# Squares of the residual tiles beside the products, and state readings between the levels of an inverse

## The diff under test

A residual projection squares each tile of `x` on ScalarE once it has been added up; VectorE adds up the squares in SBUF, except in the channel mixer, where TensorE sums all eight. The sum stays in PSUM bank 3. The consumer's block takes mean, root and reciprocal. Only the first norm keeps a block for its squares. The output is stored in four pieces. The readings of the HGRN states are made in groups of four, six of the eight groups between the levels, into a bank of their own, and `first` has two banks in place of three.

```diff
-def rms_norm(core, x, weight, out):
+def sum_squares(core, x, squares):
...
+class Squares:
+    def __init__(self, core, x, squares, total):
+        self.core, self.x, self.squares, self.total = core, x, squares, total
+        self.made0, self.squared0, self.added0 = core.residual_made.at, core.residual_squared.at, core.squares_added.at
+    def square(self, act, k):
+        act.wait_ge(self.core.residual_made.sem, self.made0 + k + 1)
+        self.core.residual_squared.inc(act.activation(self.squares[:, k, :], self.x[:, k, :], ACT.Square))
+    def add(self, dve, k):
+        core = self.core
+        dve.wait_ge(core.residual_squared.sem, self.squared0 + k + 1)
+        if k > 1:
+            dve.wait_ge(core.squares_added.sem, self.added0 + k - 1)
+        core.squares_added.inc(dve.tensor_tensor(self.squares[:, 0, :], self.squares[:, 0, :], self.squares[:, k, :],
+                                                 ALU.add))
+    def total_of_added(self, pe):
+        core = self.core
+        core.square_total = self.total
+        pe.wait_ge(core.squares_added.sem, self.added0 + KC - 2)
+        pe.matmul(self.total[:, 0:T], core.ones, self.squares[:, 0, :], start=True, stop=False)
+        pe.wait_ge(core.residual_squared.sem, self.squared0 + KC)
+        core.squares_summed.inc(pe.matmul(self.total[:, 0:T], core.ones, self.squares[:, KC - 1, :], start=False, stop=True))
+    def total_of_each(self, pe):
+        core = self.core
+        core.square_total = self.total
+        for k in range(KC):
+            pe.wait_ge(core.residual_squared.sem, self.squared0 + k + 1)
+            last = pe.matmul(self.total[:, 0:T], core.ones, self.squares[:, k, :], start=k == 0, stop=k == KC - 1)
+        core.squares_summed.inc(last)
 class Norm:
...
-    def __init__(self, core, x, weight, out, squares, root, hi=None, lo=None):
+    def __init__(self, core, x, weight, out, root, hi=None, lo=None):
...
-            half = KC // 2
-                def _(act):
-                    for k in range(half):
-                        core.act_done.inc(act.activation(squares[:, k, :], x[:, k, :], ACT.Square))
-                    act.wait_ge(core.dve_done.sem, dve0 + half + 1)
-                    core.act_done.inc(act.activation(root, root, ACT.Sqrt))
...
-                @block.vector
-                def _(dve):
-                    for k in range(half, KC):
-                        core.dve_done.inc(dve.tensor_tensor(squares[:, k, :], x[:, k, :], x[:, k, :], ALU.mult))
-                    dve.wait_ge(core.pe_done.sem, pe0 + 1)
-                    core.dve_done.inc(dve.tensor_scalar(root, total[:, 0:T], 1.0 / D_MODEL, RMS_EPS, ALU.mult, ALU.add))
         self.scaled0, self.hi0, self.pool0, self.dve0 = (core.norm_scaled.at, core.norm_hi.at, core.norm_lo_pool.at,
...
     def scale(self, dve):
         core = self.core
-        dve.wait_ge(core.act_done.sem, self.rooted)
-        dve.wait_ge(core.dve_done.sem, core.dve_done.inc(dve.reciprocal(self.root, self.root)))
+        dve.wait_ge(core.squares_summed.sem, self.summed)
+        core.root_begun.inc(dve.tensor_scalar(self.root, self.total[:, 0:T], 1.0 / D_MODEL, RMS_EPS, ALU.mult, ALU.add))
+        dve.wait_ge(core.rooted.sem, self.rooted0 + 1)
+        core.root_begun.inc(dve.reciprocal(self.root, self.root))
+        dve.wait_ge(core.root_begun.sem, self.begun0 + 2)
         for k in range(KC):
             core.norm_scaled.inc(dve.scalar_tensor_tensor(self.out[:, k, :], self.x[:, k, :], self.weight[:, k:k + 1],
                                                           self.root, ALU.mult, ALU.mult))
...
+    def take_root(self, act):
+        act.wait_ge(self.core.root_begun.sem, self.begun0 + 1)
+        self.core.rooted.inc(act.activation(self.root, self.root, ACT.Sqrt))
...
-def project(core, first, n, rhs_hi, rhs_lo, dst, parts=1, residual=False, beside=None, ahead=True):
+def project_residual(core, first, n, rhs_hi, rhs_lo, x, squares):
...
+                        pe.wait_ge(core.residual_made.sem, made0 + m - RING + 1)
+                    ring.products(pe, banks[m % RING][:, 0:T], first + m,
+                                  [(rhs_hi[:, k, :], rhs_lo[:, k, :]) for k in range(KC)],
+                                  [slice(k * P, (k + 1) * P) for k in range(KC)], start=True,
+                                  stop=True).then_inc(ring.multiplied, 1)
+                sums.total_of_added(pe)
             @block.scalar
             def _(act):
                 ring.make_hi(act, first + RING)
                 for m in range(n):
...
-        core.tile_evicted.at += n
+                    if m < n - 1:
+                        ring.make_hi(act, first + m + RING + 1)
+                    sums.square(act, m)
+                ring.make_hi(act, end + RING)
...
+            def _(dve):
+                for m in range(n):
+                    dve.wait_ge(ring.multiplied, first + m + 1)
+                    core.residual_made.inc(dve.tensor_tensor(x[:, m, :], banks[m % RING][:, 0:T], x[:, m, :], ALU.add))
+                    if m >= 2:
+                        sums.add(dve, m - 1)
...
         flat = acts.rearrange("p j t -> p (j t)")
         room = Room(flat)
-        norm = Norm(core, x, norm_w, room.take([P, KC, T]), room.take([P, KC, T]), room.take([P, T]), h_hi, h_lo)
+        norm = Norm(core, x, norm_w, room.take([P, KC, T]), room.take([P, T]), h_hi, h_lo)
...
+                squares.total_of_each(pe)
...
+                norm.take_root(act)
                 ring.make_hi(act, first + 1)
                 norm.make_hi(act)
                 ring.make_hi(act, first + RING)
...
-                    ring.make_hi(act, down + j + RING + 1)
+                    if j < KEYS - 1:
+                        ring.make_hi(act, down + j + RING + 1)
                     if j + RING < KEYS:
                         make_gated_hi(j + RING)
+                for d in range(KC):
+                    squares.square(act, d)
+                ring.make_hi(act, end + RING)
...
-                    dve.tensor_tensor(x[:, d, :], sums[d][:, 0:T], x[:, d, :], ALU.add)
+                    core.residual_made.inc(dve.tensor_tensor(x[:, d, :], sums[d][:, 0:T], x[:, d, :], ALU.add))
...
-        first = core.banks(ctx, "first", 3)
+        first = core.banks(ctx, "first", 2)
         second = core.banks(ctx, "second", 4)
         (beside,) = core.banks(ctx, "spread", 1)
+        (reading,) = core.banks(ctx, "reads", 1)
         names = ("part_made", "first_made", "first_copied", "second_made", "added", "states_decayed", "spread_made",
                  "spread_used", "updated", "read_made", "logf_begun", "logf_made")
...
+                def read(n):
+                    pe.wait_ge(sem("updated"), past("updated", n + 1))
+                    for s in range(4 * n, 4 * n + 4):
+                        last = pe.matmul(reading[:, s:s + 1], states[:, s // DEC, s % DEC, :],
+                                         q[:, s // DEC, s % DEC:s % DEC + 1], start=True, stop=True)
+                    return last
...
                         n = 4 * level + g
                         if level:
                             pe.wait_ge(sem("added"), past("added", (level - 1) * 8 + 2 * g + 2))
-                        if n >= 3:
-                            pe.wait_ge(sem("first_copied"), past("first_copied", n - 2))
+                        if n >= 2:
+                            pe.wait_ge(sem("first_copied"), past("first_copied", n - 1))
                         for c in range(4 * g, 4 * g + 4):
-                            last = pe.matmul(first[n % 3][:, (c % 4) * P:(c % 4 + 1) * P], part[:, level % 2, c, :],
+                            last = pe.matmul(first[n % 2][:, (c % 4) * P:(c % 4 + 1) * P], part[:, level % 2, c, :],
                                              tu[:, c, 0, :], start=True, stop=True)
...
-                            spread(2 * (level - 1) + g // 2)
-                pe.wait_ge(sem("updated"), past("updated", SPREADS))
-                for s in range(HGRN_TILES * DEC):
-                    last = pe.matmul(beside[:, s:s + 1], states[:, s // DEC, s % DEC, :],
-                                     q[:, s // DEC, s % DEC:s % DEC + 1], start=True, stop=True)
-                inc("read_made", last)
+                            n = 2 * (level - 1) + g // 2
+                            spread(n)
+                            if n >= 2:
+                                read(n - 2)
+                read(SPREADS - 2)
+                inc("read_made", read(SPREADS - 1))
             @block.scalar
             def _(act):
...
-                        inc("first_copied", act.copy(product[:, g, :], first[(level * 4 + g) % 3][:, :]))
+                        inc("first_copied", act.copy(product[:, g, :], first[(level * 4 + g) % 2][:, :]))
...
...
-                normed = Norm(core, x, norm, h, room.take([P, KC, T]), room.take([P, T]), h_hi, h_lo)
+                sum_squares(core, x, room.take([P, KC, T]))
```

(103 more changed lines are left out.)

## The computation

```python
h = rms_norm(x, w['norm_mix'][i])        # x * rsqrt(mean(x * x) + eps) * weight
...                                      # layer 0: RWKV-7 beside HGRN2; layer 1: Mamba-2
x = x + mix
x = x + peer_ffn(rms_norm(x, w['norm_ffn'][i]), ...)   # product keys, 16384 experts of one neuron
...
y = rms_norm(x, w['norm_final'])
```

## Where the time went without the edit

| quantity | value |
|---|---|
| time, median of 3 runs | 2532.32 us (2531.22 to 2532.73) |
| profiled execution, own time | 2530.99 us |
| profiled execution, span from first to last instruction | 2529.2 us |
| TensorE busy | 2347.5 us, 93% of the span |
| VectorE busy | 1711.5 us, 68% |
| GpSimd busy | 1668.3 us, 66% |
| ScalarE busy | 1106.7 us, 44% |
| mean granted TensorE clock | 0.955 of full speed |

### Its profile

How to read it: one execution, slowest core, us unless ns; L and a number is a source line. 1 busy time by engine, 2 the same in 40 slices (tenths; PEclk the granted TensorE clock), 3 DMA queues, 4 the chain that set the end, 5 groups by cost and what they waited for, 6 DMA issues and landing times. The chain is left out here.

```text
span 2529.2 us, 46381 instructions
## 1 busy us (share of the span) xinstructions
PE 2347.5 (93%) x19048; PEld 2231.8 (88%) x19048; DVE 1711.5 (68%) x2777; ACT 1106.7 (44%) x1877; POOL 1668.3 (66%) x716
## 2 busy tenths in 40 slices
PE   6977878999999999999979875899999999999998
PEld 5957857999999999999969832889999999999997
DVE  4776452795677368888869276259767762888887
ACT  4512233455554444444436421334555544444443
POOL 5704015687666788888858544757866668888885
PEclk9978888999999999999989987999999999999999
DMA  4410003455444555555535442345544445555553
GB/s 156 157 44 34 34 31 130 138 181 165 143 143 144 167 183 183 180 180 183 180 104 182 164 150 108 109 144 166 177 149 143 143 150 184 181 179 183 182 178 124
DMA packets 101794, 370.27 MB, mean 146 GB/s; under 512 B 15344, under 2 KB 15696, under 8 KB 98256
## 3 DMA queue, kind: packets, MB, share of 16 engines
q1 hardware_dynamic: 101584, 367.30, 45.1%
HBM read 352.67 MB, written 14.58 MB: 145 GB/s over the span
## 5 line engine op out<-in xcount | busy, mean ns | idle before, releaser
L307 POOL TENSOR_TENSOR weights_halves<-weights_raw,weights_halves 128x1024 fp32r<-128x1024 f32 x638 | 1541.1, 2418 | 567.6 <-ACT weights_halves L299 567.2
L299 ACT CAST weights_halves<-weights_raw 128x1024 fp32r<-128x1024 f32 x638 | 670.2, 1051 | 945.5 <-PE peer L330 480.3
L818 DVE TENSOR_TENSOR gated<-acts,gated 128x264 fp32r<-128x264 f32 x256 | 615.9, 2407 | 127.0 <-ACT gated L705 127.0
L330 PE MATMUL peer<-ffn_in_hi,weights_halves 128*128 128x264 f32 x4608 | 651.1, 288 | 10.8 <-ACT ffn_in_hi L223 10.8
L330 PEld LDWEIGHTS peer<-ffn_in_hi,weights_halves 128*128 128x128 f32 x4608 | 591.1, 189 | 17.9 <-issue 12.4
L316 PE MATMUL peer<-gated,weights_halves 128*128 128x264 f32 x2048 | 583.2, 285 | 0.0
L314 PE MATMUL peer<-gated,weights_halves 128*128 128x264 f32 x2048 | 581.2, 284 | 0.0
L315 PE MATMUL peer<-gated,weights_halves 128*128 128x264 f32 x2048 | 579.9, 283 | 0.0
L315 PEld LDWEIGHTS peer<-gated,weights_halves 128*128 128x128 f32 x2048 | 386.0, 188 | 0.0
L314 PEld LDWEIGHTS peer<-gated,weights_halves 128*128 128x128 f32 x2048 | 385.4, 188 | 0.0
L316 PEld LDWEIGHTS peer<-gated,weights_halves 128*128 128x128 f32 x2048 | 384.3, 188 | 0.0
(11 more groups left out here) (463 smaller groups left out, 2376.4 us busy)
## 6 DMA issues: line engine op xcount, KB each, us to landing
weights_raw<-in_up SPq DMA_DIRECT2D x256, 512.0 KB, 3.5
weights_raw<-in_down SPq DMA_DIRECT2D x256, 512.0 KB, 3.5
weights_raw<-in_ssm_w_in SPq DMA_DIRECT2D x40, 512.0 KB, 3.5
weights_raw<-in_w_q SPq DMA_DIRECT2D x32, 512.0 KB, 3.5
weights_raw<-in_ab_w_in SPq DMA_DIRECT2D x30, 512.0 KB, 3.5
weights_raw<-in_ssm_w_out SPq DMA_DIRECT2D x16, 512.0 KB, 3.5
states<-in_ssm_in SPq DMA_DIRECT2D x8, 1024.0 KB, 6.9
ssm_sample<-states SPq DMA_DIRECT2D x8, 1024.0 KB, 4.8
```

The costliest lines, as they stand in the source:

```text
L299: act.copy(self.halves[:, 0, slot, :], self.raw[:, slot, :]).then_inc(self.hi_made, 1)
L307: pool.tensor_tensor(self.halves[:, 1, slot, :], self.raw[:, slot, :], self.halves[:, 0, slot, :].bitcast(F32), ALU.subtract).then_inc(sel ...
L330: ins = pe.matmul(out, self.halves[:, half, n % RING, at], both[side], start=start and half == 0 and side == 0 and k == 0, stop=stop and h ...
L818: core.gated_lo.inc(dve.tensor_tensor(a_lo[:, j % RING, :], acts[:, j, :], a_hi[:, j % RING, :].bitcast(F32), ALU.subtract))
```

## Forecast, written ahead of the run

The prediction took a chain between two large products, with TensorE mostly standing still, to bound the kernel around the change. Norms and store sum to 17.3 us, readings add 6: together 23 us, so 2509 us, range 2502 to 2518.

## Measured

Faster: a run takes 0.98% less time than it did.

| quantity | before | after |
|---|---|---|
| time, median | 2531.77 us (4 runs, 2531.07 to 2532.73) | 2507.66 us (4 runs, 2504.34 to 2509.66) |
| ratio to before, 95% interval | | 0.9902 (0.989 to 0.9914) |
| profiled execution, own time | 2530.99 us | 2508.94 us |
| its span | 2529.2 us | 2507.1 us |

The kernel became faster by 24.1 us, 1.0%. The two profiled spans differ by 22.1 us, as the profiled execution before was 0.8 us faster than its median and the one after 1.3 us slower. The table cuts them at events that both traces show: the first product of a stage, the last addition to `x`, the final reciprocal. It lists what each stretch took.

What follows compares the result with a forecast made beforehand.

Steps and rivals of the forecast that it cites:

- The inner norms: Three norms between stages: with squares made beside the preceding product, they give back 5.6, 4.2 and 4.2 us.
- the block's end: At the inner norms: the last square stands ahead of the ring's last cast on ScalarE, ending the block 0.9 us later.
- the old price: Squares' start to reciprocal before the change: 8.4 us at one inner norm, 7 us assumed for each of the other two.
- the 1.9 us that table load and root should take: In the consumer's block: ScalarE's table load, 1.28 us, and the root together take about 1.9 us before the reciprocal.
- The final norm: Norm behind the last product: no such cast there, but the sum ends the block later; gain 2.7 us.
- the estimate that its sum ends the block about 0.9 us later: At the final norm: only the last tile's add, square and sum remain behind the last product, costing about 0.9 us.
- The store in four pieces: Output store at the end, which waited for all eight tiles: in four pieces its last part is shorter, gaining 1.5 us.
- The first norm: Norm at the start: keeps its squares, gets the table load behind the block's border and loses 0.9 us.
- The readings: In the inverse: 48 passes moved between levels cost some 5.8 us instead of 9.5; with the last update's wait, 6 us gained.
- The feared cost of two banks: Strongest way to slower: first products wait for copies, 0.9 us in 18 groups, 16 us; 2540 us in all; chance slower 0.03.

## Afterwards

### Why the prediction was right, and which terms were mis-sized

The prediction said 2509 us, between 2502 and 2518, from 23 us gained; measured were 2507.66 us and 24.1 us. The main cause is that TensorE stands still for a shorter time at the four norms behind the first: squares and sum were in a block of their own, and now most of them run beside products. With the norms and the store changed alone the kernel took 2514.92 us, 16.8 us less than before; some 2.2 us of this are the store. The rest is the state readings, moved between the levels of the inverse, where TensorE ran at the higher clock: with the readings moved alone the kernel took 2523.05 us, 8.7 us less by the times and 7.3 us less in their own stretch of the traces (81.28 to 74.01 us). Point by point:

- **The inner norms, 5.6 + 4.2 + 4.2 us forecast, 6.7 + 4.8 + 5.3 us in the traces.** The mechanism was right: the reciprocal came 6.9 to 8.4 us behind the block's border before, and comes 0.9 to 1.8 us behind it now, while the block's end moved back by 0.7 us, for which 0.9 was put down. The forecast took the old price from the trace as a whole; a part of it was TensorE's clock: ahead of the first channel mixer the 16 passes of the sum took 6.70 us at a granted clock of 0.56, at the final norm 3.83 us at 1.00. Ahead of Mamba-2 the stretch stays long, 15.8 us, because ten DMA issues stand in a block of their own behind the sum (1273.59 to 1279.40 in the kernel after); neither the forecast nor the change touches it. The mis-sized term was the 1.9 us that table load and root should take at each norm. Ahead of both channel mixers there is no table load, and the reciprocal begins 0.92 us behind the start of the mean at both: the table that ScalarE had loaded last served the root too. A load taken from one norm's rows was written into the sum for all. The Trainium skill (ScalarE: Activation LUTs, section "Table sets: the hidden batching unit") says that tables are loaded as sets of functions, not one by one; this trace agrees: ahead of both channel mixers square and root followed one another without a load.
- **The final norm, 2.7 us forecast, 0.7 us in the traces.** The step that failed is the estimate that its sum ends the block about 0.9 us later: it was 3.1 us. The forecast left only the last tile's share of the sum behind the last product; in the channel mixer all eight squares are summed there, 16 passes in 3.72 us, and at the final norm no cast of a coming tile hides them. With seven of the eight products left out, the reciprocal came 4.01 us after the last product instead of 5.88, so 1.9 us of this are those seven; the rest is the addition and the square of the last tile and its own product.
- **The store in four pieces, 1.5 us forecast, 2.2 us in the traces**: from the reciprocal to the end 7.63 us in place of 9.79.
- **The first norm, 0.9 us lost by the forecast, 1.2 us by the two traces**: the table load now stands behind the block's border, as forecast. The size is not settled: in the four traces with the new norms the first product began 0.6 to 2.2 us later than before.
- **The readings, 6 us forecast, 7.2 us in the trace.** The price was rightly taken from other products between the levels, but a little too high: it was put at 0.12 us a pass and was 0.10 (eight passes in 0.81 us), which is about 1 us over 48 passes. Why a pass is cheaper there is the granted clock, 1.00: alone behind the levels the first 11 passes also took 0.11 us each at 1.00, and 52 later ones 0.21 us at 0.50. The feared cost of two banks was small: the four groups of first products took 3.76 us in a level of the kernel after (260.00 to 263.76) and 3.57 in one of before (243.74 to 247.31), and in no level more than 0.2 us longer than before. With the readings put back behind the levels and all else changed, the stretch was 81.27 us again, so the norms have no share in it.
- **What the forecast did not have**: Mamba-2, of which the change touches only the output projection, took 4.2 us more in the profiled execution, 335.5 us in place of 331.4. Of this, 2.9 us lie ahead of the first product of its scan (134.9 us in place of 132.0), where TensorE waited 3.4 us at a stretch for VectorE's convolution, behind casts and subtractions that split numbers into bf16 parts and were held while GpSimd ran. With the same Mamba-2 code, the kernel with the norms and the store changed alone and the one without seven of the eight products in the channel mixers' sums waited 0.5 us there, and both took 131.0 us to the scan. With the remainders of these splits in PSUM, not SBUF, the hold on them was gone, and the way to the scan took 130.2 us. Each kernel was profiled once, so whether the changed kernel always meets the hold is not shown. What follows from the scan on took 197.9 to 202.5 us in the six traces; this scatter was not traced.

The terms as measured add up to 25.6 us (6.73 + 4.77 + 5.26 + 0.69 + 2.16 - 1.22 + 7.19), the whole to 22.1 us in the traces; the difference is the 4.2 us of that stage, less 0.7 us in small changes of others. So the close agreement of 2509 and 2507.66 us is in part luck, from errors of both signs: the final norm and Mamba-2 took 2 and 4 us, and the other norms, the store and the readings gave some 4 us more than was put down.

### What to carry to other kernels

Work that must follow a product but needs only finished tiles belongs beside the products of the tiles behind; what counts then is only the last tile's chain, and this must be followed to the event that ends the block, once for every place, since a cast may hide a sum in one place and nothing hides it in another. A table load belongs into a sum only where the trace of that very place shows one. A short product has two prices: here a pass of one column took 0.11 us at the higher clock and 0.21 us at the lower one, and a place between long rows of products, where the higher clock was granted, halved it, as its operands were ready by then.

### What the runs showed of the hardware

A VectorE operation with its operands in SBUF can be held by GpSimd: a cast of 32 x 264 took 0.29 us, or 1.75 us where it ended 0.16 us behind a GpSimd subtraction that began before it, and a subtraction took 0.42 or 2.49 us. With input or output in PSUM the same operations took 0.42 to 0.45 us, also while GpSimd ran. The Trainium skill (SBUF — State Buffer, section "Who interferes with whom") says that VectorE and GpSimd share one pair of ports, that the one that begins first keeps it for its whole instruction, and that a VectorE instruction with two SBUF inputs, or a cast in a mode that uses two ports, contends for it; this trace agrees: in the kernel after the two held operations ended at 1354.89 and 1357.72 us, just behind GpSimd's 1354.73 and 1357.43. Another page of the Trainium skill (VectorE: DVE Perf Modes, section "Why PSUM operands drop a tier") has it that a PSUM operand rules out the mode with two SBUF ports; the casts agree, 0.43 us with PSUM in place of 0.29. So a little speed of one operation buys independence from another engine.

The price of the readings went with the granted clock. In the kernel before, behind a wait of 1.9 us, the first 11 passes ran at 1.00 and took 0.11 us each, and 52 later ones at 0.50 and took 0.21, though TensorE was busy without a gap (11.00 of 11.00 us); between the levels, at 1.00, a pass cost 0.10. And identical code differed by 6.7 us in the Mamba-2 stage from one execution to another (328.8 to 335.5 us): a difference of two profiles in one stage is not yet an effect of the change.
